# Tail of a hybrid attention and HGRN2 layer on 8 cores: values of attention from whole 32-bit operands, units reordered, norm in halves, merge by two heads

## The chip, the cores and the metric

The kernel runs on one Trainium2 chip, as one program on all 8 of its cores. Each core has TensorE (PE: matrix products, with weight loads PEld), VectorE (DVE), ScalarE (ACT), GpSimd (POOL) and SyncE (SP), which here issues every DMA. The metric is device time in microseconds of the slowest core; the median of several runs is given.

## The reference

One layer over 512 latent tokens and 256 context tokens, width 1024, in float32. What matters for the change is what follows the input projections:

```
w   = softmax(q1 k1^T) - lam * softmax(q2 k2^T)          # 8 heads, 768 keys
o_a = w @ v          with v = h @ W_v                    # attention
o_h = HGRN2 scan, forward + backward, values h @ W_i     # 8 heads, 128x128 state
ya  = rms(o_a) * subln_gain * 0.8 * silu(h @ W_zA)
yh  = rms(o_h) * hgrn_gain        * silu(h @ W_zH)
y   = (sigmoid(h @ W_gA) * (ya @ w_ba) + sigmoid(h @ W_gH) * (yh @ w_bh)) @ w_o
out = x + gate * y
```

## The kernel before

Each core owns 64 of the 512 latent tokens (TOK) and reads all 768. Weights come as units of 256 columns (1 MB, `UC`), in the order of the list `UNITS`. A unit is loaded by SP into a raw buffer (`RAW`, `wraw`), and most are then split into two parts that TensorE reads as fp32r: ACT writes the rounded upper part (`split_hi`, L840), then DVE or GpSimd the rest, unit minus upper part (`split_lo`, L1135 on DVE, L1508 on GpSimd). `lower_on_pool` names the units split on GpSimd: four of the 16 tail units. A product of such a unit (`product`, L454 and L455) is 16 instructions of 256 columns with the two parts of the tokens side by side in 128 rows; ACT copies it to `prod` (L857) and `join` (L508) adds the two parts of the tokens and transposes with the constant `sel`.

Values are never computed for all 768 tokens. `token_sums` (L439 to L441) first sums the token rows `hk` with the weights, for each block of 128 features: 8 rounds for the scan (weights `ATh`, `ATl`), 8 for attention (`wTh`, `wTl`). The values' weights come after. The scan's values (`scan_values`, L524, units i) take whole 32-bit weights and sums: the unit's 128x128 blocks are the stationary operand, 64 columns move, and the hardware carries each such product out as two instructions, 32 a unit. Attention's values (`attention_values`, L540, units v) take split weights and split sums: `sumA` upper by ACT (L1061), lower by DVE (`sum_low`, L1455), results through `prod_v` and a join of its own (L494).

The tail after the token sums, in TensorE's order: values v0 to v3; wbh0 to wbh3 (scan branch times `w_bh`); wba0 to wba3 (attention branch times `w_ba`); 16 products without a use (`keep_clock`, L781); wo0 to wo3. Beside it, for each branch: ACT squares and copies the values (L1082, L1083), TensorE sums squares over partitions (`norm_sums`, L776), ACT takes the root (L1087), DVE the reciprocal (L1440), the product with gain and root (L1441) and with z (L1442), ACT the upper part (L1092) and DVE the lower (L1449). The two branches meet in `mT` (L1475 to L1481). The last lines, L1489 and L1493, apply the gate and add `x`.

The order is written out by hand, once per engine, and each engine runs its list strictly in order. Engines meet through semaphores alone. SP's list is `UNITS`: ahead of each load it waits until the unit that was in the raw buffer before has been split or used, and everything behind that load waits too. The raw buffers are a ring of three, one more (`wraw_more`) and, once the token sums are done, `wraw_tail`. The split buffers of the tail are five (`wtail`).

Of the kernel before, what the change touches and what calls it, by code (L numbers as in the profile page):

```python
# [23 lines left out]
P = 128  # L24
D = 1024
# [42 lines left out]
TAIL = units_of("v", "wbh", "wba", "wo")  # L68
OWN = MOD + units_of("hq", "q", "zH", "zA", "gA", "gH") + TAIL
FINISHED = ("hq", "q", "zH", "zA", "gA", "gH", "gv", "i", "wbh", "wba", "wo")  # L70
# [57 lines left out]
UNITS += TAIL  # L128
# [3 lines left out]
PLAIN = [n for n, (m, u) in enumerate(UNITS) if m == "i"]  # L132
# [4 lines left out]
RAW = []  # L137
for _n, _unit in enumerate(UNITS):
    _t = _n - (len(UNITS) - len(TAIL))
    if _unit in MOD:  # L140
        RAW.append((0, 1, 2, RING)[_n % 4])
    elif _t >= 0 and _t % 4 == 3:
        RAW.append(RING if _t == 3 else RING + 1)
    else:
        RAW.append((_n - len(MOD) - max(_t, 0) // 4) % RING)
# [3 lines left out]
def lower_on_pool(m):  # L149

    what, u = UNITS[SPLIT[m]]
    if m >= FIRST_TAIL:
        return m - FIRST_TAIL in (2, 6, 8, 13)
    return False

LOWER = {True: [m for m in range(len(SPLIT)) if lower_on_pool(m)],
         False: [m for m in range(len(SPLIT)) if not lower_on_pool(m)]}


# [12 lines left out]
def hybrid_layer(nc, a, out):  # L174
    with ExitStack() as ctx:
# [5 lines left out]
        def place(name, shape, dt=F32, offset=None):  # L181
# [15 lines left out]
        HOWN = top[0]  # L197
        hown = place("hown", [P, KB, 2, TOK], F32R)
        prod_v = place("prod_v", [P, 2, 2 * UC], offset=HOWN)
# [49 lines left out]
        cum = place("cum", [P, KB_N + 1])  # L249
        raw2 = place("raw2", [P, 2, 2, 2 * UC], offset=scans)  # L250
# [16 lines left out]
        wraw += [place("wraw_more", [P, KB, UC], offset=A0 + 4096), wraw_tail]  # L267
# [22 lines left out]
        sumA = [place(f"sumA{k}", [P, HEADS, 2, TOK], F32R, offset=o) for k, o in enumerate(  # L290
            [KT + 4096 * i for i in range(4)] + [scans + 4096 * i for i in range(3)] + [HT + 40960])]
        sq = place("sq", [P, HO], offset=KT + 16384)
        root = place("root", [P, HO], offset=KT + 18432)
        oS = place("oS", [P, HO], offset=KT + 20480)
# [15 lines left out]
        raw_in = [sem(f"raw_in{i}") for i in range(RING + 2)]  # L310
        hi_ready, lo_pool, lo_dve = sem("hi_ready"), sem("lo_pool"), sem("lo_dve")
# [23 lines left out]
        sum_ready, sum_copied, sum_lower = sem("sum_ready"), sem("sum_copied"), sem("sum_lower")  # L335
# [37 lines left out]
        def lo_wait(eng, m):  # L373

            pool = lower_on_pool(m)
            eng.wait_ge(lo_pool if pool else lo_dve, LOWER[pool].index(m) + 1)

# [10 lines left out]
        def own_wait(eng, what):  # L388

            eng.wait_ge(joined, OWN.index((what, 3)) + 1)  # L390

# [3 lines left out]
        def _(sp):  # L395
# [7 lines left out]
            for n in range(len(UNITS)):  # L403
# [11 lines left out]
                if RAW[n] >= RING and n >= len(MOD):  # L415

                    sp.wait_ge(sum_ready, KB if RAW[n] == RING else 2 * KB)
# [17 lines left out]
        def _(pe):  # L435
# [50 lines left out]
            def join(what, u):  # L486
# [3 lines left out]
                if what == "v":  # L490
                    for cb in range(2):
                        j = 2 * u + cb
                        for part in range(2):
                            last = mm(ps[6][:, j * TOK:(j + 1) * TOK],  # L494
                                      prod_v[:, o % 2, (2 * cb + part) * P:(2 * cb + part + 1) * P], c["sel"],
                                      start=(part == 0), stop=(part == 1))
                    last.then_inc(joined, 1)
                    return
                if (what, u) == ("hq", 0):
                    pe.wait_ge(mod_final, 4)  # L500
                    pe.wait_ge(tables_in, 16)
                elif u == 0:
                    pe.wait_ge(own_free, FINISHED.index(what))

                dst = ps[6 if (what, u) == ("wo", 3) else 7]
# [22 lines left out]
            def attention_values(u):  # L528

                o = OWN.index(("v", u))  # L530
                m = split_index("v", u)
                lo_wait(pe, m)
                pe.wait_ge(prod_copied, o - 1)
                for cb in range(2):
                    dst = ps[3 + o % 2][:, cb * UC:(cb + 1) * UC].rearrange("p (a c) -> p a c", a=2)
                    for k in range(KB):
                        if u == 0 and cb == 0:

                            pe.wait_ge(sum_lower, k + 1)
                        last = mm(dst, sumA[k][:, 2 * u + cb, :, :].rearrange("p a t -> p (a t)"),  # L540
                                  split_buffer(m)[:, :, k, cb * P:(cb + 1) * P], start=(k == 0), stop=(k == KB - 1))
                last.then_inc(prod_ready, 1)
# [181 lines left out]
            def token_sums(d, n, wt_h, wt_l):  # L724
# [3 lines left out]
                if n >= KB + 2:  # L728
                    pe.wait_ge(sum_lower, n - KB - 1)
# [44 lines left out]
            def norm_sums(n):  # L774
                pe.wait_ge(o_copied, n + 1)
                mm(ps[2], ones[:], sq[:], start=True, stop=True).then_inc(oss_ready, 1)  # L776

            def keep_clock(n):

                for _ in range(n):  # L780
                    mm(ps[5], yAL[:, 0, :, :].rearrange("p a t -> p (a t)"),  # L781
                       yAL[:, 0:4, :, :].rearrange("p k a t -> p (k a t)"), start=True, stop=True)


# [6 lines left out]
            for d in range(KB):  # L791
# [3 lines left out]
                if d == 5:  # L795
                    norm_sums(0)

            for u in range(4):
                attention_values(u)
                if u > 0:  # L800
                    join("v", u - 1)
            join("v", 3)
            pe.wait_ge(yl_ready, 1)
            for u in range(4):
                product("wbh", u, lambda k: yHL[:, k, :, :].rearrange("p a t -> p (a t)"))
                if u == 0:
                    norm_sums(1)
                else:
                    join("wbh", u - 1)
            join("wbh", 3)  # L810
            for what, src, n in (("wba", yAL, 2), ("wo", mHL, 3)):
                if what == "wo":
                    keep_clock(16)
                pe.wait_ge(yl_ready, n)
                for u in range(4):
                    product(what, u, lambda k: src[:, k, :, :].rearrange("p a t -> p (a t)"))
                    if u > 0:
                        join(what, u - 1)
                join(what, 3)

        @block.scalar
        def _(act):
# [3 lines left out]
            def split_hi(m):  # L826
# [5 lines left out]
                if j == 1:  # L832

                    act.wait_ge(plain_used, len(PLAIN))
# [12 lines left out]
            def prod_copy(what, u):  # L847
# [5 lines left out]
                if what == "v":  # L853
                    dst, src = prod_v[:, o % 2, :], ps[3 + o % 2]
                else:
                    dst, src = prod[rows, o % 2, :], ps[3 + o % 2][rows, 0:UC]
                f(dst, src, ACT.Copy).then_inc(prod_copied, 1)  # L857
# [195 lines left out]
            def sum_copy(n):  # L1053
# [6 lines left out]
                else:  # L1060
                    f(sumA[n - KB][:, :, 0, :], ps[n % 2].rearrange("p (h t) -> p h t", h=HEADS),  # L1061
                      ACT.Copy).then_inc(sum_copied, 1)
# [13 lines left out]
            def branch_copy(n, bank):  # L1076

                if n == 0:
                    act.wait_ge(plain_used, len(PLAIN))
                else:  # L1080
                    own_wait(act, "v")
                f(sq[:], ps[bank], ACT.Square).then_inc(o_copied, 1)  # L1082
                f(oS[:], ps[bank], ACT.Copy)  # L1083

            def branch_root(n):
                act.wait_ge(oss_ready, n + 1)
                f(root[:], ps[2], ACT.Sqrt, scale=1.0 / P, bias=epsv[:, 0:1]).then_inc(oroot_ready, 1)  # L1087

            def upper(dst, src, n):

                act.wait_ge(y_ready, n)
                f(dst[:, :, 0, :], src[:].rearrange("p (k t) -> p k t", k=KB), ACT.Copy).then_inc(yh_ready, 1)  # L1092

            for d in range(KB):
                sum_copy(KB + d)
                if d == 2:
                    split_hi(FIRST_TAIL)
                elif d == 4:
                    branch_copy(0, 7)
                    split_hi(FIRST_TAIL + 1)  # L1100
                elif d == 5:
                    branch_root(0)
                    split_hi(FIRST_TAIL + 2)

            copies = {3: ["v0"], 4: ["v1"], 5: ["v2"], 6: ["v3"], 8: ["wbh1", "wbh2"], 9: ["wbh3"], 10: ["wba0"],
                      11: ["wba1"], 13: ["wba2", "wba3"], 15: ["wo0", "wo1", "wo2", "wo3"]}
            for j in range(3, len(TAIL)):
                split_hi(FIRST_TAIL + j)
                if j == 3:
                    upper(yHL, yH, 1)  # L1110
                elif j == 7:
                    branch_copy(1, 6)
                    prod_copy("wbh", 0)
                    branch_root(1)
                elif j == 9:
                    upper(yAL, yA, 2)
                for unit in copies.get(j, ()):
                    prod_copy(unit[:-1], int(unit[-1]))
                if j == 13:
                    upper(mHL, mT, 3)  # L1120

        @block.vector
        def _(dve):
# [6 lines left out]
            def split_lo(m):  # L1130
# [5 lines left out]
                                ALU.subtract).then_inc(lo_dve, 1)  # L1136

            def next_lo(*unit):
                m = split_index(*unit) + SLOTS
                if m < FIRST_TAIL and not lower_on_pool(m):  # L1140
# [297 lines left out]
            def branch_norm(n, dst, gain, z):  # L1438
# [275 lines left out]
```

## Time and profile before

| | us |
|---|---|
| median of 3 runs (lowest, highest) | 519.49 (518.97, 519.75) |
| profiled execution | 520.65 |
| its span, slowest core | 519.1 |
| spans of the 8 cores | 512.6 to 519.1 |
| PE busy | 476.7 (92%) |
| DVE, ACT, POOL busy | 331.3, 239.9, 88.4 |

The profile's page gives busy time by engine, the span in 40 slices, the DMA queues, the chain of work that ended last, and the costliest groups of instructions. A share of busy time is a mean over the whole kernel; the token sums and projections fill most of it, the tail is a ninth. A "releaser" is what ended an engine's idle time.

### The profile page before, as it was taken

To read this page: it belongs to the slowest core of one execution; us is meant where nothing else is said; L and a number is where in the kernel's file an instruction comes from. 1 tells how busy PE (TensorE), PEld (TensorE's weight loads), DVE (VectorE), ACT (ScalarE), POOL (GpSimd) and SP (SyncE) were. 2 spreads that over 40 slices of the span, in tenths; PEclk is the share of its full clock that TensorE was granted. 3 is DMA by queue.
4 is the path that set the end of the run, shared out by engine and by line. 5 is a ranking of instruction groups with operands and counts; after the bars stand their busy time and mean duration, and the time that the engine had idled before them with its cause. 6 is when DMAs were issued, how large, how long until landed. Compare 5 with 4: busy or idle time off the path is not lost.

```text
span 519.1 us, 8820 instructions; the slowest of 8 cores (512.6 to 519.1 us)
## 1 busy us (share of the span) xinstructions
PE 476.7 (92%) x3224; PEld 426.6 (82%) x3224; DVE 331.3 (64%) x480; ACT 239.9 (46%) x334; POOL 88.4 (17%) x84
## 2 busy tenths in 40 slices
PE   0996889799999999999999999998999999989777
PEld 0874569798998888989999999996888888879767
DVE  1668796857758798687385757475654212386964
ACT  2677556632444533454164544265332212558552
POOL 0100110000000000000469771324000000033330
PEclk9998999799999999999999999999999999989899
DMA  7997256544354424546304041300214042754660
GB/s 202 340 321 244 112 202 211 198 122 162 122 172 153 163 94 151 190 167 218 116 3 163 9 155 32 133 0 2 87 76 163 8 175 82 254 230 172 245 234 21
DMA packets 12745, 76.60 MB, mean 148 GB/s; under 512 B 1376, under 2 KB 1952, under 8 KB 5024
## 3 DMA queue, kind: packets, MB, share of 16 engines
q1 hardware_dynamic: 12704, 76.05, 42.6%
q8 instruction: 26, 0.43, 0.3%
q14 instruction: 15, 0.12, 0.1%
HBM read 75.79 MB, written 0.26 MB: 146 GB/s over the span
## 4 chain that ended last, share of the span: by engine, by line
PE 77%; DVE 8%; ACT 5%; issue 4%; DMA 3%; POOL 2%; ACTq 0%; DVEq 0%; SPq 0%; POOLq 0%
PE PS L439 15%; PE PS L440 14%; PE PS L441 14%; PE PS L454 5%; PE PS L455 5%; DVE wsplit L1135 3%; PE PS L605 3%; PE PS L524 3%; PE PS L508 2%; PE PS L748 2%; ACT wsplit L840 2%; PE PS L595 2%; PE PS L540 2%; PE PS L594 2%; DMA xt<-tokens 2%
## 5 line engine op out<-in xcount | busy, mean ns | idle before, releaser
L1135 DVE TENSOR_TENSOR wsplit<-wraw,wsplit 128x2048 fp32r<-128x2048 f32 (+1 forms) x57 | 115.0, 2026 | 43.0 <-ACT wsplit L840 41.4
L840 ACT ACTIVATE wsplit<-wraw 128x2048 fp32r<-128x2048 f32 (+1 forms) x58 | 97.2, 1678 | 7.6 <-DMA wraw<-w_units 7.6
L439 PE MATMUL PS<-hT,wsplit 128*128 128x512 f32 (+1 forms) x192 | 71.0, 370 | 2.4 <-DVE hT L1178 2.1
L441 PE MATMUL PS<-hT,wsplit 128*128 128x512 f32 (+1 forms) x192 | 69.0, 359 | 0.0
L440 PE MATMUL PS<-hT,wsplit 128*128 128x512 f32 (+1 forms) x192 | 69.0, 359 | 0.0
L439 PE MATMUL PS<-wsplit,hT 128*128 128x256 f32 x192 | 55.3, 288 | 0.0
L441 PE MATMUL PS<-wsplit,hT 128*128 128x256 f32 x192 | 54.3, 283 | 0.0
L440 PE MATMUL PS<-wsplit,hT 128*128 128x256 f32 x192 | 54.3, 283 | 0.0
L454 PE MATMUL PS<-wsplit,hown 128*128 128x256 f32 x192 | 47.1, 285 | 1.6 <-POOL hown L1522 1.6
L455 PE MATMUL PS<-wsplit,hown 128*128 128x256 f32 x192 | 46.1, 280 | 0.0
L439 PEld LDWEIGHTS PS<-hT,wsplit 128*128 128x128 f32 x192 | 37.0, 193 | 8.8 <-issue 3.8
L440 PEld LDWEIGHTS PS<-hT,wsplit 128*128 128x128 f32 x192 | 37.1, 193 | 5.4 <-issue 0.5
L441 PEld LDWEIGHTS PS<-hT,wsplit 128*128 128x128 f32 x192 | 36.9, 192 | 5.4
L454 PEld LDWEIGHTS PS<-wsplit,hown 128*128 128x128 f32 x192 | 36.2, 188 | 2.3 <-issue 2.0
L439 PEld LDWEIGHTS PS<-wsplit,hT 128*128 128x128 f32 x192 | 36.8, 191 | 0.3
L440 PEld LDWEIGHTS PS<-wsplit,hT 128*128 128x128 f32 x192 | 36.8, 192 | 0.0
L441 PEld LDWEIGHTS PS<-wsplit,hT 128*128 128x128 f32 x192 | 36.8, 192 | 0.0
L455 PEld LDWEIGHTS PS<-wsplit,hown 128*128 128x128 f32 x192 | 36.1, 188 | 0.2
L986 ACT ACTIVATE raw<-PS 128x512 f32<-128x512 f32 x12 | 7.2, 599 | 50.7 <-PE PS L441 37.2
L1312 DVE TENSOR_REDUCE ssn<-raw 128x8 f32<-128x512 f32 x12 | 8.2, 686 | 32.3 <-ACT raw L987 32.3
L508 PE MATMUL PS<-small,prod 128*128 128x64 f32 x144 | 21.7, 276 | 6.9 <-ACT prod L857 6.4
L605 PE MATMUL PS<-rms_diag,xt 128*128 128x128 f32 x96 | 14.9, 323 | 14.2 <-DVE rms_diag L1185 14.0
(250 smaller groups left out, 1031.7 us busy)
## 6 DMA issues: line engine op xcount, KB each, us to landing
wraw<-w_units SPq DMA_DIRECT2D x54, 1024.0 KB, 5.8
wraw<-w_f SPq DMA_DIRECT2D x8, 512.0 KB, 3.5
wraw<-w_b SPq DMA_DIRECT2D x8, 512.0 KB, 3.4
xt<-tokens SPq DMA_DIRECT2D x3, 1024.0 KB, 13.7
wraw_more<-w_units SPq DMA_DIRECT2D x3, 1024.0 KB, 8.6
wraw_tail<-w_units SPq DMA_DIRECT2D x3, 1024.0 KB, 7.7
small<-small SPq DMA_DIRECT2D x1, 705.5 KB, 6.5
xo<-x_own SPq DMA_DIRECT2D x1, 256.0 KB, 5.0
```

The source lines that it names most:

```text
L439: mm(dst, xh, yh, start=first, stop=False)
L440: mm(dst, xh, yl, start=False, stop=False)
L441: return mm(dst, xl, yh, start=False, stop=last)
L454: mm(dst, both(k), split_buffer(m)[:, 0, k, :], start=(k == 0), stop=False)
L455: last = mm(dst, both(k), split_buffer(m)[:, 1, k, :], start=False, stop=(k == KB - 1))
L508: last = mm(dst[:, j * TOK:(j + 1) * TOK], prod[:, o % 2, cb * P:(cb + 1) * P], c["sel"], start=True, stop=True)
L524: last = mm(ps[7][:, o], wraw[RAW[n]][:, k, cb * P:(cb + 1) * P], sumH[:, k, o], start=(k == 0), stop=(k == KB - 1))
L540: last = mm(dst, sumA[k][:, 2 * u + cb, :, :].rearrange("p a t -> p (a t)"), split_buffer(m)[:, :, k, cb * P:(cb + 1) * P], start=(k == 0) ...
L594: mm(dst, kf[:, s, f_at[t]], qdec[:, s, 0, :], start=True, stop=False)
L605: last = mm(two(b)[:, k * P:(k + 1) * P], xt[:, t, k * P:(k + 1) * P], rms_diag[:, t, :], start=True, stop=True)
L840: f(split_buffer(m)[:, 0, :, 0:w], raw_unit(n), ACT.Copy).then_inc(hi_ready, 1)
L1135: v.tensor_tensor(s[:, 1, :, 0:w], raw_unit(n), s[:, 0, :, 0:w].bitcast(F32), ALU.subtract).then_inc(lo_dve, 1)
```

## The change

- Attention's values take the form of the scan's: whole weights from the raw buffer, whole sums (`sumA` is one plain tensor), results straight into two banks, no split, no `prod_v`, no join. `sum_low` is gone.
- TensorE computes wbh0 ahead of the values of attention, between the token sums and v0, and joins it behind v0. The other wbh units follow the values.
- The norm of attention is taken in halves of four heads (`attention_norm`, `attention_square`, `attention_root`, `attention_branch`), the first while the values of the second are computed. The copies of the values to `oS` are gone: DVE reads PSUM.
- The merge is done by units of two heads (`merge`, `merged_upper`, `merged_lower`), and wo0 and wo1 begin with the part that is there. `keep_clock` is gone.
- Nothing of the tail is split on GpSimd; DVE takes all 12 lower parts that remain.
- The order of loads becomes v0, wbh0, v1, v2, wbh1, v3, wbh2, wbh3, wba, wo. A new raw buffer `wraw_scan` holds wbh0, wbh1, wbh2, wbh3, wba1 and wo2 one after the other; v0 goes to `wraw_more`, wba0 and wo1 to `wraw_tail`, the rest to the ring.

The core of the diff:

```diff
+UNITS += [("v", 0), ("wbh", 0), ("v", 1), ("v", 2), ("wbh", 1), ("v", 3), ("wbh", 2), ("wbh", 3)]
+UNITS += units_of("wba", "wo")
+PLAIN = [n for n, (m, u) in enumerate(UNITS) if m in ("i", "v")]
+HOME = {("v", 0): RING, ("wba", 0): RING + 2, ("wba", 1): RING + 1, ("wo", 1): RING + 2, ("wo", 2): RING + 1}
+HOME.update({_unit: RING + 1 for _unit in units_of("wbh")})
-        return m - FIRST_TAIL in (2, 6, 8, 13)
...
 def attention_values(u):
-                        last = mm(dst, sumA[k][:, 2 * u + cb, :, :].rearrange("p a t -> p (a t)"),
-                                  split_buffer(m)[:, :, k, cb * P:(cb + 1) * P], start=(k == 0), stop=(k == KB - 1))
+                        if u == 0 and cb == 0:
+                            pe.wait_ge(sum_copied, KB + k + 1)
+                        last = mm(ps[HALF_BANK[u // 2]][:, at], wraw[RAW[n]][:, k, cb * P:(cb + 1) * P], sumA[:, k, o],
+                                  start=(k == 0), stop=(k == KB - 1))
...
 TensorE, behind the token sums
+            tail_product("wbh", 0)
+            attention_values(0)
+            join("wbh", 0)
+            attention_values(1)
+            attention_values(2)
+            attention_norm(0)
+            attention_values(3)
+            tail_product("wbh", 1, 0, 4)
+            attention_norm(1)
+            tail_product("wbh", 1, 4, KB)
+            tail_product("wbh", 2)
+            join("wbh", 1)
+            tail_product("wbh", 3)
+            join("wbh", 2)
+            tail_product("wba", 0)
+            join("wbh", 3)
+            tail_product("wba", 1)
+            join("wba", 0)
+            tail_product("wba", 2)
+            join("wba", 1)
+            tail_product("wba", 3)
+            join("wba", 2)
+            tail_product("wo", 0, 0, 4)
+            join("wba", 3)
+            tail_product("wo", 1, 0, 4)
+            tail_product("wo", 0, 4, KB)
+            tail_product("wo", 1, 4, KB)
+            tail_product("wo", 2)
+            join("wo", 0)
+            join("wo", 1)
+            tail_product("wo", 3)
+            join("wo", 2)
+            join("wo", 3)
...
 ScalarE, from the attention sums on
             for d in range(KB):
                 sum_copy(KB + d)
                 if d == 2:
+                    tail_hi("wbh", 0)
                 elif d == 4:
+                    scan_square()
+                    tail_hi("wbh", 1)
                 elif d == 5:
+                    scan_root()
+                elif d == 6:
+                    scan_upper()
+                    tail_hi("wbh", 2)
+            tail_hi("wbh", 3)
+            prod_copy("wbh", 0)
+            tail_hi("wba", 0)
+            attention_square(0)
+            tail_hi("wba", 1)
+            attention_root(0)
+            attention_square(1)
+            attention_upper(0)
+            attention_root(1)
+            prod_copy("wbh", 1)
+            tail_hi("wba", 2)
+            prod_copy("wbh", 2)
+            attention_upper(1)
+            tail_hi("wba", 3)
+            prod_copy("wbh", 3)
+            tail_hi("wo", 0)
+            prod_copy("wba", 0)
+            tail_hi("wo", 1)
+            prod_copy("wba", 1)
+            merged_upper(0)
+            prod_copy("wba", 2)
+            merged_upper(1)
+            tail_hi("wo", 2)
+            prod_copy("wba", 3)
+            merged_upper(2)
+            merged_upper(3)
+            tail_hi("wo", 3)
+            for u in range(4):
+                prod_copy("wo", u)
...
 VectorE
+            tail_lo("wbh", 0)
+            tail_lo("wbh", 1)
+            scan_branch()
+            scan_lower()
+            tail_lo("wbh", 2)
+            tail_lo("wbh", 3)
+            tail_lo("wba", 0)
+            attention_branch(0)
+            tail_lo("wba", 1)
+            attention_lower(0)
+            attention_branch(1)
+            attention_lower(1)
+            tail_lo("wba", 2)
+            tail_lo("wba", 3)
+            scan_gated()
+            tail_lo("wo", 0)
+            merge(0)
+            merge(1)
+            merged_lower(0)
+            tail_lo("wo", 1)
+            merged_lower(1)
+            merge(2)
+            merge(3)
+            merged_lower(2)
+            merged_lower(3)
+            tail_lo("wo", 2)
+            tail_lo("wo", 3)
...
+            def attention_branch(i):
+                at = half_columns(i)
+                dve.wait_ge(oroot_ready, 2 + i)
+                link(v.reciprocal(root[:, at], root[:, at]))
+                link(v.scalar_tensor_tensor(yA[:, at], ps[HALF_BANK[i]][:, 0:HO // 2], gAs[:, 0:1], root[:, at],
+                                            ALU.mult, ALU.mult))
+                v.tensor_tensor(yA[:, at], yA[:, at], zg["zA"][:, at], ALU.mult).then_inc(y_ready, 1)
+            def merge(u):
+                at = unit_columns(u)
+                dve.wait_ge(joined, OWN.index(("wba", u)) + 1)
+                link(v.tensor_tensor(mT[:, at], ps[UNIT_BANK[u]][:, 0:P], zg["gA"][:, at], ALU.mult))
+                v.tensor_tensor(mT[:, at], mT[:, at], mH[:, at], ALU.add).then_inc(y_ready, 1)
```

`tail_hi` and `tail_lo` are `split_hi` and `split_lo` of the named unit. `scan_branch`, `scan_upper` and `scan_lower` do for the scan what L1440 to L1442, L1092 and L1449 did, `scan_gated` what L1475 did.

## Rows read from the trace of the kernel before

**Rows 1.** Spans and mean granted clock of the cores.
```profile
core 1: 516.5 us, clock 0.973
core 2: 519.1 us, clock 0.980
```

**Rows 2.** Busy time by stretch, core 2: us, PE, PEld, DVE, ACT, POOL, clock, DMA.
```profile
460.00:480.00 20.00, 17.87 (x132) 16.94 (x131) 14.24 (x10) 15.65 (x16) 4.58 (x1) 0.91 0.58 215
480.00:500.00 20.00, 16.46 (x125) 16.07 (x124) 16.43 (x9) 12.32 (x14) 5.69 (x2) 0.91 0.77 268
```

**Rows 3.** Chain of work that ended last: start, us, what.
```profile
438.75 3.52 PE PS L524 x32
...
457.00 3.56 DVE yH L1441
...
467.40 0.84 PE PS L494 x8
468.24 1.96 PE PS L540 x16
...
479.54 3.35 DVE root L1440
482.99 2.67 DVE yA L1441
...
501.25 2.80 DVE mT L1481
...
505.56 0.50 issue
```

**Rows 4.** TensorE in order of time: start, duration, line, operands, [idle before].
```profile
459.39 0.87 PE L540 MATMUL PS<-wsplit,sumA 128*128 128x256 f32 x6
462.09 0.35 PE L540 MATMUL PS<-wsplit,sumA 128*128 128x256 f32 x1 [1.83 <-DVE sumA L1455]
...
474.78 0.37 PE L454 MATMUL PS<-wsplit,yHL 128*128 128x256 f32 x1
...
487.59 0.96 PE L508 MATMUL PS<-small,prod 128*128 128x64 f32 x4 [2.85 <-ACT prod L857]
...
506.07 0.36 PE L454 MATMUL PS<-wsplit,mHL 128*128 128x256 f32 x1 [2.08 <-DVE mHL L1449]
...
515.46 0.63 PE L508 MATMUL PS<-small,prod 128*128 128x64 f32 x4 [0.29 <-ACT prod L857]
```

**Rows 5.** GpSimd in order of time, its first split of the tail.
```profile
455.39 4.61 POOL L1508 TENSOR_TENSOR wsplit<-wraw,wsplit 128x2048 fp32r<-128x2048 f32 x1 [98.99 <-ACT wsplit L840]
```

**Rows 6.** Groups by line and shape: count, busy us, mean ns, idle before.
```profile
L840 ACT ACTIVATE wsplit<-wraw 128x2048 fp32r<-128x2048 f32 x8 | 15.2, 1906 | 0.0
L1135 DVE TENSOR_TENSOR wsplit<-wraw,wsplit 128x2048 fp32r<-128x2048 f32 x7 | 16.0, 2289 | 4.6 <-ACT wsplit L840 4.6
L1368 DVE SCALAR_TENSOR_TENSOR qu<-qr,vecs,qroot 128x512 f32<-128x512 f32 x1 | 0.8, 751 | 0.1
L1442 DVE TENSOR_TENSOR yH<-yH,zH_out 128x512 f32<-128x512 f32 x1 | 0.7, 692 | 0.1
L1493 DVE TENSOR_TENSOR mT<-mT,xo 128x128 f32<-128x128 f32 x1 | 0.3, 292 | 0.1
```

**Rows 7.** Loads: SP's issue at 460.07; landings of single issues; core 0's.
```profile
460.07 0.33 SPq L418 DMA_DIRECT2D wraw<-w_units  x1
...
wraw<-w_units SPq DMA_DIRECT2D x1, 1024.0 KB, 4.8
...
wraw<-w_units SPq DMA_DIRECT2D x1, 1024.0 KB, 5.3
...
wraw_tail<-w_units SPq DMA_DIRECT2D x1, 1024.0 KB, 8.6
...
DMA to landing us min/median/max: 5.8/7.0/12.3
```

**Rows 8.** Busy time and clock in one stretch of 2 us.
```profile
488.00:490.00 2.00, 2.00 (x11) 2.00 (x11) 2.00 (x1) 1.24 (x1) 0.00 (x0) 0.50 0.63 262
```

More of the change, by code:

```diff
@@ L249, in hybrid_layer @@
         cum = place("cum", [P, KB_N + 1])
+        wraw_scan = place("wraw_scan", [P, KB, UC], offset=scans)
         raw2 = place("raw2", [P, 2, 2, 2 * UC], offset=scans)
@@ L489, in join @@
                 pe.wait_ge(prod_copied, o + 1)
[L490 to L498, printed above, removed]
                 if (what, u) == ("hq", 0):
@@ L501, in join @@
                     pe.wait_ge(tables_in, 16)
+                elif what == "wba":
+                    for cb in range(2):
+                        last = mm(ps[UNIT_BANK[u]][:, cb * TOK:(cb + 1) * TOK], prod[:, o % 2, cb * P:(cb + 1) * P],
+                                  c["sel"], start=True, stop=True)
+                    last.then_inc(joined, 1)
+                    return
                 elif u == 0:
                     pe.wait_ge(own_free, FINISHED.index(what))
-                dst = ps[6 if (what, u) == ("wo", 3) else 7]
+                dst = ps[2 if (what, u) == ("wo", 3) else 7]
                 for cb in range(2):
@@ L795, in _ @@
                 if d == 5:
[L796 to L809, printed above, removed]
-            join("wbh", 3)
[L811 to L819, printed above, removed]
+                    scan_norm()
+            tail_product("wbh", 0)
[13 more added lines that the diff above has]
+            tail_product("wba", 0)
+            join("wbh", 3)
+            tail_product("wba", 1)
[15 more added lines that the diff above has]
+            join("wo", 3)
         @block.scalar
@@ L852, in prod_copy @@
                     act.wait_ge(joined, o - 1)
[L853 to L857, printed above, removed]
+                f(prod[rows, o % 2, :], ps[3 + o % 2][rows, 0:UC], ACT.Copy).then_inc(prod_copied, 1)
             act.wait_ge(small_in, 16)
@@ L1096, in _ @@
                 if d == 2:
-                    split_hi(FIRST_TAIL)
+                    tail_hi("wbh", 0)
                 elif d == 4:
-                    branch_copy(0, 7)
-                    split_hi(FIRST_TAIL + 1)
+                    scan_square()
+                    tail_hi("wbh", 1)
                 elif d == 5:
[L1102 to L1120, printed above, removed]
+                    scan_root()
[31 more added lines that the diff above has]
+                prod_copy("wo", u)
         @block.vector
@@ L1472, in _ @@
-            lower(yAL, yA, 2)
-            split_lo(first + 9)
-            own_wait(dve, "wbh")
-            v.tensor_tensor(mH[:], ps[7], zg["gH"][:], ALU.mult).then_inc(own_free, 1)
-            for j in (10, 11, 12):
-                split_lo(first + j)
-            own_wait(dve, "wba")
-            link(v.tensor_tensor(mT[:], ps[7], zg["gA"][:], ALU.mult))
-            dve.sem_inc(own_free, 1)
-            v.tensor_tensor(mT[:], mT[:], mH[:], ALU.add).then_inc(y_ready, 1)
-            lower(mHL, mT, 3)
@@ L1587, in _ @@
                                 ALU.subtract).then_inc(ATl_ready, 1)
-            for m in range(FIRST_TAIL, len(SPLIT)):
-                if lower_on_pool(m):
-                    split_lo(m)
 def core_order(r):
```

220 lines of the change are left out of this document (114 added, 106 removed).

## Prediction

> **What bounds the kernel now.** I read first the spans of the cores [rows 1]: core 2 ends last, at 519.1 us, 2.6 us behind core 1, so it sets the time (core 5 ends with it). The profiled execution took 520.65 us, 1.55 more than its span and 1.16 more than the median of the runs, 519.49. I sum against the 519.1 us span of core 2 and subtract the gain from the median.
>
> Second, busy time by stretch [rows 2]. The reader is to see that TensorE is full to 460 us and no longer after it (17.9 and 16.5 us in two stretches of 20): up to the end of the token sums nothing but TensorE matters, and the change touches nothing there that TensorE waits for. Its DVE lowers of the sums and its copy of `o` go, but only from idle time. So the case lies in the last 59.7 us, from 459.39, where the values of attention begin [rows 4], to 519.1.
>
> Third, the chain of waits in that stretch [rows 3]. It changes engines all the time: root, reciprocal and `yH` on DVE, splits of weights, `yA`, `mT`. Four DVE pieces there are much longer than their kind: `yH` 3.56, `yA` 2.67, `mT` 2.80, and a split of 3.97 where 2.29 is usual [rows 3, 6]. Each lies over one of the four GpSimd splits of some 4.6 us; the first of them ends at 460.00 [rows 5], and `yH` 0.55 us behind it.
>
> **The change, part by part.** I follow core 2's times forward.
>
> *Values of attention.* Before: 4 products of 16 instructions at 0.12 us (1.96) and 4 joins of 0.84, 11.2 us [rows 3]. After: 4 units of the form of L524, 32 instructions each, 3.52 us [rows 3]; 14.1 us. TensorE gets 2.9 us more. Off ACT go 4 splits (1.91 each [rows 6]), 4 `prod_v` copies and 2 copies of `o`; off DVE and POOL 4 lower parts; off DVE also 8 lowers of sums. On paper this frees more than it costs, but only where those engines are late.
>
> *The first branch.* The root stays at 453.4 and the reciprocal ends at 456.9. `yH` without GpSimd takes 0.75 (the same form at L1368 [rows 6]), and the product with z 0.69: 458.5 instead of 461.3. ACT's upper part ends at 459.2, the lower part at 459.95, TensorE starts wbh0 at about 460.1 and ends it at 462.1, then values 0 until 465.6.
>
> *One buffer for four units.* Here I expect a new wait. All of wbh0 to wbh3, then wba1, are loaded into `wraw_scan`, each only once the unit before it has been split by DVE. wbh2 has landed by 457.2 (issued when DVE has split wbh1, at about 452.4, as a load of before that landed 4.8 later [rows 7]), but is split on ACT only behind `scan_upper` (459.2 to 461.0), and by DVE until 463.4. SP issues wbh3 at 463.5 (SP passed a wait 0.07 us after its GpSimd split in a like place, 460.00 to 460.07 [rows 5, 7]). wba0 goes out 0.4 behind it. The first of such a pair landed after 5.3 us, the second after 8.6 [rows 7]; so wbh3 is there at 468.8. ACT stands at its upper part all that time, and the copy of product wbh0 is queued behind it: split until 470.7, copy 471.1. TensorE has `join("wbh", 0)` ahead of values 1, so it idles from 465.6 to 471.2, 5.6 us, where the old order had idle gaps of 1.8 and 2.9 [rows 4]. The join after a stall took 0.96 busy, 0.74 until the next product [rows 4]; values 1 and 2 end at 479.0, the half norm (0.45) at 479.4.
>
> *Which of two ends last.* ACT takes the first half root only behind the upper part of wba1. That is a second turn of the same buffer: DVE splits wbh3 until 473.1, load issued 473.2, landed 5.3 later at 478.5, ACT until 480.5, root half (0.45 for 256 columns, an estimate from the 0.7 for 512 by the slope of the DVE rows) 481.0. The TensorE way gives 479.9. So the root, call it T = 481.0, is set by the buffer and not by TensorE. Before, the reciprocal of `yA` began at 479.54 [rows 3]: the change is 1.5 us late here.
>
> *From T to the end,* DVE is the engine that does not rest. Halves: reciprocal 1.75, product from PSUM 0.45, product with z 0.42, links and hand-overs 0.3: 2.9 each. By the rows, columns cost 1.04 ns and each instruction some 0.16 us [rows 6] (0.69 for 512, 0.29 for 128; 6.5 a column for the reciprocal). After T: first half 2.9; wba1 2.2 (splits follow each other at 2.2) 5.1; lower 0.35; second half 2.9, 8.35; upper and lower 1.0, 9.3; wba2 and wba3 4.4, 13.7; `mH` 0.7; wo0 2.2, 16.7; merges 0 and 1 at 0.7 each, 18.1; lower 0.3; wo1 2.2; lower 0.3, 20.9. TensorE needs 0.5 to start again after DVE (505.56 to 506.07 [rows 3, 4]), 4 instructions 0.5, join of wba3 0.4: 22.3. Merge 3 0.8, upper and lower 0.65: 23.75. wo2 2.2: 25.95; wo3 28.15. TensorE: 0.5 to start, wo2 1.9, two joins 0.75, wo3 1.95: 31.05, and the last join begins 0.85 later (the one before it 0.55, and the idle 0.29 ahead of the last [rows 4]): T + 31.9 = 512.9. TensorE has values 3, wbh1 to wba3 (7 products of 1.95), 6 joins of 0.36 and the second half norm done by T + 19.4, ahead of DVE's 20.9, so there TensorE waits for DVE.
>
> The end behind the last join is as before, 519.1 − 515.46 = 3.65: 516.55. Gain 519.1 − 516.55 = 2.55 us.
>
> *Checked the other way.* wbh0 and the values are done late: 482.5, when only three wbh units remain, against 474.8 before with four [rows 4]. That is 5.7 us lost (7.7 less one unit of 2). Won are: GpSimd's overlaps on DVE (1.9 in `yA`, 2.1 in `mT` and 1.7 in a split; `yH`'s 2.8 counts only for the start), the low-clock stretch of 1.7 us before wba, and the gap from the last wba join to wo, about 500 to 506.07 [rows 4], which merging by units shrinks to about 2. `keep_clock` goes with it; its 16 instructions lay in that gap and cost nothing.
>
> *Unseen costs, bounded.* The landings of the two turns: 4.8 each (the earliest on core 2) makes it 1.0 faster; 8.6 each, 6.6 slower [rows 7]; I take 5.3, the row with a like pair. Product from PSUM with a scalar of 256 columns: between 0.42 and half of 3.55 (1.8); nearest is L1368 in kind, so 0.45; both ends differ by 2.7 for two halves. TensorE's 64-column units after the stall: between no loss and doubling at the lower clock for one stretch, 0 to 1.7 us, or two, 3.4; I take at most the 1.1 that the buffer's way hides.
>
> *A rule of the skill.* The row: behind the gap of 2.9 us that ended at 487.59 the granted clock was 0.50 from 488 to 490, 1.2 instead of 2.4 GHz, with 11 TensorE instructions in 2 us [rows 8]. Each of the two stretches of 20 us, one with the gap of 1.8 and one with that of 2.9, has a mean of 0.91 [rows 2]: 0.09 x 20 / 0.5, or 3.6 us at the lower level. The Trainium skill ("TensorE: Matmul & The Clock Gate", What's actually happening) says that the throttled state is the default and that activity releases it, which speaks against a change that puts a 5.6 us stall ahead of the values; by it TensorE's way would be the later one. What that comes to is worked out as a rival, from the rows.
>
> **The rivals.** *The low clock decides.* A low stretch of 3.4 us (the 3.6 less the rounding of 0.91) costs 1.7 us of work. One puts values 2 and the norm at 481.1, the root at 481.8: gain 1.8, still in my range. Two make it T = 483.4: 518.95, gain 0.15. For it: the stall is the longest of the tail. Against: each gap of before brought one such stretch and not two [rows 2], and part of the low clock may fall into the idle time itself.
>
> *The buffer's loads come late: slower.* The two turns lie in series on the way to the root of the slowest core. With one at 8.6 and one at 6.5, T = 485.5: 521.05, 1.95 slower; median 521.4. The point is where the two landings sum to 13.15 instead of 10.6. For it: on core 0 none of 12 loads landed before 5.8, with median 7.0 [rows 7]. Against: core 0 ends 3.8 us ahead of core 2 and can lose that much first, and at 473 hardly another load is in flight.
>
> *More comes back.* Both loads at 4.8 (T = 480.0) and the two TensorE restarts on wo's path at 0.1 instead of 0.5: gain 2.55 + 1.0 + 0.8 = 4.35, median 515.1. For it: nothing in the tail then hurries DVE. Against: 0.5 is what the one such place shows [rows 3].
>
> **How the numbers follow.** Forecast (gain 1.5 to 3.6, 515.9 to 518.0): 0.50, likeliest 519.49 − 2.55 = 516.9. More back (below 515.9): 0.17. Low clock decides (518.0 to 520): 0.17. Late loads, slower: 0.16. The range from 514.8 to 519.9 leaves about 0.2 out, mostly above. What a measurement can tell from no change is 0.2%, 1.04 us, so faster means below 518.45: 0.50 + 0.17 + a part of the low-clock case, 0.07 = 0.74; same 0.12; slower 0.14.
>
> **What would show it.** Right: TensorE idle for 5 to 6 us ahead of the first join of wbh, ended by the copy of `prod`, which follows a wsplit on ACT that waited for a load; DVE above 0.8 busy from the first half root to the splits of wo3; no DVE product above 1 us apart from the reciprocals; wo's first product some 6 us earlier than 506.07 and then waiting for DVE. Wrong: no such gap (then T is earlier and the gain above 4), values of attention longer than 3.6 us a unit, a span of cores 0, 1, 6 or 7 above core 2's, or the token sums ending at another time than 459.4 on core 2.

## The result

The changed kernel is slower. Its median is 529.17 us (527.78 the lowest of four runs), that of the kernel before, run beside it, 519.23: ratio 1.018 (95% interval 1.0145 to 1.0211). The forecast was 516.9. Some executions of each of these kernels, here one of four with 546.62 us, fall into a slower state in which the cores of one die show a lower clock; medians are of all executions, the ratios and intervals of the others alone. The profiled execution took 528.82 us, 1.5 more than the span of its slowest core.

Spans and clock of the fastest and the slowest core of after, to be held against [rows 1]:

```profile
core 6: 521.2 us, clock 0.964
core 7: 527.3 us, clock 0.958
```

All eight cores have a mean clock of 0.958 to 0.964, where core 2 of before had 0.980. So I read the windows of the tail next (core 7: us, PE, PEld, DVE, ACT, POOL, clock, DMA), the same stretches as [rows 2]:

```profile
460.00:480.00 20.00, 14.91 (x92) 14.83 (x92) 6.88 (x3) 6.77 (x7) 0.00 (x0) 0.68 0.45 162
480.00:500.00 20.00, 20.00 (x100) 19.64 (x100) 7.95 (x8) 4.90 (x8) 0.00 (x0) 0.56 0.50 186
500.00:520.00 20.00, 18.52 (x153) 17.93 (x153) 17.38 (x20) 12.97 (x18) 0.00 (x0) 1.00 0.33 127
```

From 480 to 500 TensorE is busy for all 20 us and does 100 instructions, where in the next 20 us it does 153 in 18.5. DVE, which the forecast has as the engine that never rests, is busy 8 us of 20. TensorE in order of time, core 7 (start, duration, line, operands, idle before):

```profile
460.08 0.36 PE L800 MATMUL PS<-wsplit,yHL 128*128 128x256 f32 x1 [0.76 <-DVE yHL L1509]
...
462.05 3.68 PE L540 MATMUL PS<-sumA,wraw_more 128*128 128x64 f32 x32
470.74 1.08 PE L510 MATMUL PS<-small,prod 128*128 128x64 f32 x4 [5.01 <-ACT prod L884]
471.62 13.86 PE L540 MATMUL PS<-sumA,wraw 128*128 128x64 f32 x64
485.27 1.17 PE L780 MATMUL PS<-sq,ones 128*128 128x256 f32 x2
486.23 6.93 PE L540 MATMUL PS<-sumA,wraw 128*128 128x64 f32 x32
```

The first unit of 32 instructions takes 3.68 us. Then comes the idle time of 5.01 us, and the three units behind it (a row of two, x64, and a row of one) take 6.93 each. ACT on the same core shows what the join waited for:

```profile
468.30 1.91 ACT L871 ACTIVATE wsplit_w<-wraw_scan 128x2048 fp32r<-128x2048 f32 x1 [6.88 <-DMA wraw_scan<-w_units]
470.12 0.37 ACT L884 ACTIVATE prod<-PS 128x256 f32<-128x256 f32 x1
...
486.83 0.48 ACT L1123 ACTIVATE root<-PS,vecs 128x256 f32<-128x256 f32 x1 [5.90 <-PE PS L780]
```

And the windows of core 7 around it:

```profile
408.50:418.50 10.00, 10.00 (x91) 9.96 (x90) 1.11 (x2) 1.58 (x3) 0.00 (x0) 1.00 0.26 86
...
466.00:468.00 2.00, 0.00 (x0) 0.00 (x0) 0.00 (x0) 0.00 (x0) 0.00 (x0) 0.75 1.00 422
...
474.00:476.00 2.00, 2.00 (x11) 2.00 (x11) 1.11 (x1) 0.00 (x0) 0.00 (x0) 0.50 0.85 319
...
490.00:492.00 2.00, 2.00 (x11) 2.00 (x11) 2.00 (x2) 0.00 (x0) 0.00 (x0) 0.50 0.00 0
...
496.00:498.00 2.00, 2.00 (x13) 2.00 (x12) 1.50 (x1) 0.72 (x3) 0.00 (x0) 0.57 0.94 373
498.00:500.00 2.00, 2.00 (x20) 2.00 (x19) 1.17 (x3) 2.00 (x3) 0.00 (x0) 1.00 0.98 401
```

The granted clock falls to its lower level, 1.2 GHz, while TensorE waits, and stays there beside 27 us of a fully busy TensorE (2.00 of 2.00 us in each stretch), of which 20 are the 64-column units. It comes back at 497.7 (the 0.57 of 496 to 498), 4.8 us after the 256-column products of wbh1 began at 492.92. Earlier, 10 us of 64-column products without idle time (408.5 to 418.5, two units of the scan in the same form among them) ran at 1.00. This is the theory, call it A: **an idle gap beside units of 64 columns costs the clock for all that follow, since they don't bring it back here; the wider products behind them do.** The rival, B: a long run of such units is slow by itself at this place, whatever comes before, or the time is lost behind the values (the load of wba1, ACT's order, merging). One thing these kernels can't tell apart: the units multiply whole float32 operands, each product as two instructions, and the wider products multiply split fp32r ones, so "64 columns" below stands for this form as a whole.

### The profile page after: what moved, and what is told of

Its sections match the earlier page's. It is cut to its first block, busy times and chain, and to the rows that moved or that the text cites. A ratio compares the mean times of both kernels' runs of the same rounds, so it can differ in the third digit from the quotient of the medians.

```text
span 527.3 us, 8839 instructions; the slowest of 8 cores (521.2 to 527.3 us)
## 1 busy us (share of the span) xinstructions
PE 485.4 (92%) x3242; PEld 436.5 (83%) x3242; DVE 319.1 (61%) x485; ACT 230.6 (44%) x330; POOL 69.9 (13%) x80
## 4 chain that ended last, share of the span: by engine, by line
PE 81%; DVE 5%; ACT 5%; issue 4%; DMA 2%; POOL 1%; POOLq 1%; ACTq 0%; DVEq 0%; SPq 0%
PE PS L443 15%; PE PS L444 14%; PE PS L445 14%; PE PS L458 4%; PE PS L459 4%; PE PS L540 4%; PE PS L605 3%; PE PS L526 3%; PE PS L510 3%; DVE wsplit L1197 2%; PE PS L800 2%; PE PS L801 2%; PE PS L746 2%; ACT wsplit L871 2%; PE PS L595 2%
## 5 line engine op out<-in xcount | busy, mean ns | idle before, releaser
L1197 DVE TENSOR_TENSOR wsplit<-wraw,wsplit 128x2048 fp32r<-128x2048 f32 (+1 forms) x51 | 101.2, 1995 | 38.0 <-ACT wsplit L871 36.5
L871 ACT ACTIVATE wsplit<-wraw 128x2048 fp32r<-128x2048 f32 (+1 forms) x51 | 84.0, 1648 | 5.9 <-DMA wraw<-w_units 5.7
L445 PE MATMUL PS<-wsplit,hT 128*128 128x256 f32 x192 | 54.3, 283 | 0.0
L444 PE MATMUL PS<-wsplit,hT 128*128 128x256 f32 x192 | 54.3, 283 | 0.0
L510 PE MATMUL PS<-small,prod 128*128 128x64 f32 x128 | 19.5, 278 | 8.7 <-ACT prod L884 8.2
```

The lines of the kernel that those rows point to most:

```text
L444: mm(dst, xh, yl, start=False, stop=False)
L445: return mm(dst, xl, yh, start=False, stop=last)
L510: last = mm(dst[:, j * TOK:(j + 1) * TOK], prod[:, o % 2, cb * P:(cb + 1) * P], c["sel"], start=True, stop=True)
L871: f(split_buffer(m)[:, 0, :, 0:w], raw_unit(n), ACT.Copy).then_inc(hi_ready, 1)
L1197: v.tensor_tensor(s[:, 1, :, 0:w], raw_unit(n), s[:, 0, :, 0:w].bitcast(F32), ALU.subtract).then_inc(lo_ready, 1)
```

## The experiments

All are compared with the kernel before on the same chip, whose median was 519.78 (e1 to e4), 520.14 (e5 to e8) and 520.21 (e9, e10). The useless products are of 512 columns, into a bank of PSUM that nothing needs at that time; their result isn't used.

**e1 and e3: useless products in the stall, or behind it.**

```
e1:  attention_values(0)
   + keep_clock(20)
     join("wbh", 0)
e3:  join("wbh", 0)
   + keep_clock(16)
     attention_values(1)
```

> The stall of TensorE ahead of the first join of wbh (465.7 to 470.7 us in the changed kernel) is filled with 20 products of 512 columns whose result nobody reads, about 4.9 us; nothing else changes, so the copy it waits for comes no earlier. Theory A: the idle stretch lets the clock fall, and units of 64 columns do not bring it back. Then the clock stays at 1.00, values 1 to 3 take 3.5 us each instead of 6.9, the first half root is set by the split of wba1 at about 481, and the time is 516.5 to 518.5 us, 2% below the changed kernel. Theory B: the run of 64-column units lets it fall by itself: the clock goes to 0.50 within values 1 to 3 all the same, and the time is 523 to 529. Theory C (the clock is not the cause, the late copy is): the time stays at 528 to 529, since the copy is as late as before.

Measured: 529.74 us, ratio 1.0186 (1.0154 to 1.0218). The expected time was missed, and why is in the cores. The 20 products didn't fill the stall on all of them. Cores 0 and 1 of e1's profiled execution, TensorE in order of time:

```profile
464.39 4.83 PE L807 MATMUL PS<-yHL 128*128 128x512 f32 x20
469.67 0.63 PE L510 MATMUL PS<-small,prod 128*128 128x64 f32 x4 [0.46 <-ACT prod L890]
470.14 7.31 PE L540 MATMUL PS<-sumA,wraw 128*128 128x64 f32 x64
...
465.51 4.81 PE L807 MATMUL PS<-yHL 128*128 128x512 f32 x20
472.91 0.63 PE L510 MATMUL PS<-small,prod 128*128 128x64 f32 x4 [2.59 <-ACT prod L890]
473.38 13.40 PE L540 MATMUL PS<-sumA,wraw 128*128 128x64 f32 x64
```

Core 0 (upper three rows) idles 0.46 us and takes 7.31 for two units; core 1 idles 2.59 and takes 13.40. It is so on all: the four even cores idle 0.36 to 0.47 us, keep 1.00 and end at 510.9 to 514.0; the four odd ones idle 1.66 to 2.59, fall to 0.50 and end at 524.8 to 528.0. On these four the clock falls 1.0 to 1.8 us behind the end of the gap, with TensorE at work again, and no longer in the idle time as in after. Within one run, from the start of values 0 (460.90 on core 0, 462.02 on core 1) to the end, it is 53.1 us on the one and 66.0 on the other. Windows of core 1:

```profile
470.00:472.00 2.00, 0.32 (x2) 0.00 (x0) 0.00 (x0) 1.53 (x1) 0.00 (x0) 1.00 0.89 377
472.00:474.00 2.00, 1.09 (x10) 1.12 (x10) 1.51 (x1) 1.72 (x3) 0.00 (x0) 0.97 0.04 16
...
476.00:478.00 2.00, 2.00 (x11) 2.00 (x11) 1.24 (x1) 0.00 (x0) 0.00 (x0) 0.50 0.40 115
```

> The stall stays; behind the join of wbh0 and ahead of values 1 come 16 products of 512 columns without a use. Theory A: they bring the clock back to 1.00 after 3 to 5 us at 0.50; they cost 6 to 8 us, and values 1 to 3 take 3.5 us each and save 10 us: 524 to 527 us, 2 to 5 below the changed kernel, though work is added. Theory D (a long idle stretch is followed by a long low stretch, whatever runs in it): the clock stays at 0.50 until about 497 and the added products cost 7.8 us at that level: 535 to 538 us.

Measured: 523.11 us, ratio 1.0063 (1.0039 to 1.0088). The stall stays, work is added behind it, and the kernel is 6 us faster than after, just below the 524 to 527 expected. Core 1 of e3 (TensorE idled 5.16 us until 464.06, the useless products run from 464.90):

```profile
464.00:466.00 2.00, 1.94 (x7) 1.78 (x8) 1.92 (x1) 1.46 (x1) 0.00 (x0) 0.50 0.00 0
466.00:468.00 2.00, 2.00 (x6) 1.55 (x5) 1.44 (x1) 0.46 (x1) 0.00 (x0) 0.50 0.39 66
468.00:470.00 2.00, 2.00 (x8) 1.61 (x7) 0.85 (x1) 0.00 (x0) 0.00 (x0) 0.73 1.01 426
470.00:472.00 2.00, 2.00 (x18) 1.89 (x16) 0.00 (x0) 0.00 (x0) 0.00 (x0) 1.00 0.08 33
```

Four to five microseconds of 512-column products, and the clock is back at 1.00, for good: the 64-column units behind them take 7.25 for two. B falls here: the same units at the same place run at either speed, by what came before.

**e5: twelve more useless products.** `keep_clock(20)` of e1 becomes `keep_clock(32)`.

> As e1_warm_stall, where four cores still idled for 1.7 to 2.6 us ahead of the first join of wbh and those alone fell to 0.50, but with 32 products of 512 columns without a use in the stall instead of 20 (7.9 us, longer than the longest stall of 7.3 in the changed kernel). Theory A (idle time beside 64-column units lets the clock fall, and such units do not bring it back): no core idles above 0.5 us there, none falls, and though TensorE does 12 more useless products the time is 516 to 520 us, 2% below both the changed kernel and e1_warm_stall. Theory B (14 us of 64-column units fall by themselves on some cores): some cores fall as before, 527 to 530 us.

Measured: 518.75 us, ratio 0.9975 (0.9963 to 0.9988), 11 us under e1. TensorE of core 5, one of those that fell in e1:

```profile
464.64 7.55 PE L807 MATMUL PS<-yHL 128*128 128x512 f32 x32
472.10 0.63 PE L510 MATMUL PS<-small,prod 128*128 128x64 f32 x4
472.57 7.31 PE L540 MATMUL PS<-sumA,wraw 128*128 128x64 f32 x64
```

No core falls beside the values. With the clock kept, at the price of a wait that is as long as before, the change is 0.25% faster than the kernel before. That is half of the gain that was forecast (1.3 us of 2.55).

**e2: the cause of the stall taken away.** ACT copies the product before it waits for the load.

```
-  tail_hi("wbh", 3)
   prod_copy("wbh", 0)
+  tail_hi("wbh", 3)
```

> One edit: ACT copies product wbh0 ahead of the upper part of wbh3 instead of behind it, so TensorE does not stall and does nothing more. Values 0 to 3 are then one run of 14 us of 64-column units at the higher clock. Theory A: no low stretch before the half norms; the second half norm then waits for ACT, which stands at wba1's upper part until about 481; the time is 516 to 518.5 us. Theory B: the clock falls within the 14 us, the time is 520 to 527. Theory C (late loads bound the rest whatever the clock does): 525 or more.

Measured: 519.34 us, ratio 0.9994 (0.9979 to 1.0008): 10 us better than after, and just above the 518.5 expected at most. The 5 us of idle are gone and a second stall comes forth, at the first half norm. TensorE of core 7:

```profile
463.68 0.61 PE L510 MATMUL PS<-small,prod 128*128 128x64 f32 x4
464.13 7.31 PE L540 MATMUL PS<-sumA,wraw 128*128 128x64 f32 x64
473.12 0.67 PE L780 MATMUL PS<-sq,ones 128*128 128x256 f32 x2 [1.68 <-ACT sq L1119]
473.62 5.49 PE L540 MATMUL PS<-sumA,wraw 128*128 128x64 f32 x32
```

ACT's square stands behind the split of wba0, whose load lands at 470.6. Behind the gap of 1.68 the unit takes 5.49 instead of 3.68, the clock having fallen on the way.

**e4, e6: squares and roots ahead of the splits on ACT.** Built on e2; e4 puts both roots, the second square and the upper part ahead of wba1's split, and DVE's half of that split behind the second branch. e6 puts the first square ahead of wba0's split too.

```
e4 - tail_hi("wba", 1)
     attention_root(0)
     ...
     attention_root(1)
   + tail_hi("wba", 1)
e6 + attention_square(0)
     tail_hi("wba", 0)
   - attention_square(0)
```

> As e2_copy_first, and besides ACT takes both half roots, the second squares and the first upper part of attention ahead of the upper part of wba1, and DVE splits wba1 behind the second half of the branch. Theory A with my reading that the first half root is held by wba1's load: the first half root moves from about 481 to 474, and the end follows by 5 to 8 us: 509 to 513 us. If instead DVE's own queue or TensorE's products set the end, it gains less than 2 us on e2_copy_first.

> As e4_root_first, and ACT takes the first squares of attention ahead of the upper part of wba0, whose load they waited behind; in e4_root_first TensorE idled 1.2 to 1.6 us there on four of eight cores (the profiled one), and the fall to 0.50 behind it came on two of them. Theory A: no idle above 0.5 us between wbh0 and the second half norm, no low stretch there on any core, spans of 505 to 511 us, median 510 to 513.5 us. Theory B (the run of 64-column units falls by itself): low stretches on some cores remain and the time stays at 515 to 518.

Measured: e4 517.26 us, ratio 0.9957 (0.9944 to 0.9971); e6 517.24, ratio 0.9935 (0.9913 to 0.9957). Both are faster than before, and both missed their expectation. In e4 the gap at the half norm (1.23 to 1.64 us) is left on cores 1, 2, 4 and 7: on 1 and 4 the clock falls for 10.2 us, on 2 and 7 it doesn't. From the start of values 0 to the end, core 0 (no gap, no late load) needs 49.3 us, core 1 (fell) 54.9, and core 7 (didn't fall) 54.3: there TensorE idles 1.19, 1.31, 0.50 and 1.41 us ahead of four later joins, behind ACT splits that wait for loads. So the remainder has two causes of about 5 us each, the clock on some cores and the loads on others, and taking one away leaves the slowest core where it was. My expectation had only the first. In e6 that gap is gone on all, and another of 2.3 to 2.7 us stands at the join of wbh1 on cores 1, 4 and 6, where ACT waits for wba1's load. Core 1 of e6:

```profile
462.00:476.00 14.00, 14.00 (x125) 13.95 (x125) 4.53 (x3) 4.46 (x4) 0.00 (x0) 1.00 0.42 152
...
480.00:482.00 2.00, 0.19 (x2) 0.00 (x0) 1.75 (x1) 1.46 (x1) 0.00 (x0) 1.00 1.01 299
482.00:484.00 2.00, 1.13 (x5) 1.17 (x6) 1.88 (x3) 0.72 (x2) 0.00 (x0) 0.67 0.93 283
484.00:486.00 2.00, 2.00 (x11) 2.00 (x11) 1.23 (x1) 1.68 (x1) 0.00 (x0) 0.50 0.92 270
```

Fourteen microseconds, nearly all of it 64-column units with no idle between, stay at 1.00: that ends what was left of B. The gap at 480 to 483 lowers the clock as well (core 6 too, core 4 not), but 256-column products follow, and it is back within 3.4 to 6.8 us.

**e8: what merging by two heads is worth.** e6 with every merge waiting for all four joins of wba, the join of wba3 ahead of wo, and ACT's copies of wba2 and wba3 ahead of its first merged upper part.

> e6_square_first with the merge made whole again in effect: each of the four merges waits for all four wba joins, and TensorE joins wba3 ahead of wo. What merging by two heads is worth is the difference to e6_square_first: I expect 2.5 to 4.5 us, since TensorE then idles through two merges, an upper and a lower part and DVE's split ahead of them. Against it: if DVE's order of splits sets wo's start anyway, less than 1 us.

Measured: 521.15 us, ratio 1.0016 (1.0001 to 1.0032), by the ratios 4.2 us over e6, as expected. This part of the change brings what it was counted for. The wait that returns is on wo's first products (core 1 of e8, TensorE):

```profile
494.40 0.36 PE L800 MATMUL PS<-wsplit_w,mHL 128*128 128x256 f32 x1 [1.74 <-DVE mHL L1538]
...
496.81 0.55 PE L800 MATMUL PS<-wsplit_w,mHL 128*128 128x256 f32 x1 [1.69 <-DVE mHL L1538]
```

**e7: only the splits off GpSimd.** The kernel before, its four GpSimd splits of the tail done by DVE, in their places of DVE's list.

```
-  return m - FIRST_TAIL in (2, 6, 8, 13)
+  return False
...
```

> The kernel before with one part of the change: DVE takes the four lower parts of the tail that GpSimd took (wbh's neighbours in their places of the order, 2.29 us each against 4.6). DVE gets 9.2 us of work and gets rid of the 8.5 us that its own instructions were longer by beside GpSimd's. By the trace yA ends 2.8 us earlier, the first product of wba 1.2 and the merge 1.3: 517.3 to 519 us, 0.1 to 0.4% below before. If DVE's queue is what sets the tail before, it is not below.

Measured: 520.11 us, ratio 0.9998 (0.9983 to 1.0014): no gain, a miss. Core 0 of e7, DVE in order of time:

```profile
482.15 0.75 DVE L1441 SCALAR_TENSOR_TENSOR yA<-oS,vecs,root 128x512 f32<-128x512 f32 x1
...
485.60 2.29 DVE L1135 TENSOR_TENSOR wsplit_w<-wraw,wsplit_w 128x2048 fp32r<-128x2048 f32 x1
```

`yA` takes 0.75 instead of the 2.67 of [rows 3], but the split that GpSimd did beside it now stands behind it on DVE, and TensorE idles 2.20 us for it, until 488.14. DVE has all 16 lower parts of the tail here; in the change it has 12, as many as before, since the values need none.

**e9, e10: other homes for the loads.** The four wbh units and wba1 share one raw buffer in after. Here wbh3 goes to the second free buffer, wba1 to the ring, and so on.

```
-HOME = {("v", 0): RING, ("wba", 0): RING + 2, ("wba", 1): RING + 1, ("wo", 1): RING + 2, ("wo", 2): RING + 1}
-HOME.update({_unit: RING + 1 for _unit in units_of("wbh")})
+HOME = {("v", 0): RING, ("wbh", 0): RING + 1, ("wbh", 1): RING + 1, ("wbh", 2): RING + 1, ("wbh", 3): RING + 2,
+        ("wba", 0): RING + 1, ("wo", 0): RING + 1, ("wo", 1): RING + 2}
```

e9 is e6 with this, e10 is after with this alone.

> e6_square_first with other raw buffers: wbh3 goes to wraw_tail (free at the end of the token sums) instead of waiting for wbh2's split, wba0 and wo0 to wraw_scan, wo1 to wraw_tail, wba1 to wba3, wo2 and wo3 to the ring as values 1 to 3 leave it. In e6_square_first no core fell beside 64-column units, but TensorE still idled 2.3 to 2.7 us ahead of the join of wbh1 on three cores, since ACT waited for wba1's load, and again 0.4 to 1.7 us at four later joins. Theory: these idle times are loads that start late; wba1 starts 4 us earlier and the waits go: spans 503 to 509 us, median 508.5 to 513. Rival: the loads are as late in their new places since they now crowd, or DVE's splits set the end: 515 to 518.

> The changed kernel with the raw buffers of e9_loads alone and no change to any engine's order. The load of wbh3 starts about 3 to 4 us earlier, so ACT's copy of product wbh0 comes earlier and TensorE's stall ahead of its join shrinks from 5 to 7.3 us to 1.5 to 4 us. Theory A: an idle time of this length beside 64-column units still lets the clock fall on most cores and the units hold it at 0.50: the slowest core decides, 523 to 529 us. Rival (only the length of the stall counts, one us for one us): 516 to 521 us.

Measured: e9 513.79 us, ratio 0.987 (0.9854 to 0.9887), the best version, 1.3% faster than before, though just above the 513 expected at most; the slowest core ended at 512.3. No core idles over 0.5 us beside the values. What is left are gaps at later joins, as on core 4, where the copy on ACT stands behind a split that waited for a load:

```profile
485.34 0.63 PE L510 MATMUL PS<-small,prod 128*128 128x64 f32 x4 [1.20 <-ACT prod L884]
489.79 0.63 PE L500 MATMUL PS<-small,prod 128*128 128x64 f32 x4 [1.86 <-ACT prod L884]
```

e10: 527.16 us, ratio 1.0132 (1.0111 to 1.0152). The loads alone cut the stall from 5.0 to 7.3 us over the cores to 0.95 to 2.42, and the time by only 2. Cores 7 and 1 of e10, TensorE:

```profile
462.94 0.63 PE L510 MATMUL PS<-small,prod 128*128 128x64 f32 x4 [1.20 <-ACT prod L884]
463.41 7.31 PE L540 MATMUL PS<-sumA,wraw 128*128 128x64 f32 x64
...
467.71 1.08 PE L510 MATMUL PS<-small,prod 128*128 128x64 f32 x4 [1.38 <-ACT prod L884]
468.58 13.86 PE L540 MATMUL PS<-sumA,wraw 128*128 128x64 f32 x64
```

Seven of eight cores fell, for 20 to 27 us; core 7 didn't. From the start of values 0 it needs 52.2 us (458.06 to 510.3), core 1 needs 62.8 (462.65 to 525.4). Six cores idled 0.95 to 1.38 us; the one that kept its clock was at 1.20, in their middle. So the length of the gap alone doesn't say whether the clock falls; what else decides stays open. What the stall costs depends on the clock. Where it falls, both count: from the start of values 0 the seven fallen cores need 58.2 to 62.8 us, all eight of after 64.5 to 66.5, in the mean 4.9 less for stalls that are 4.5 shorter. In the time it is only 2, since the slowest core (1) begins its values at 462.65 and has one of the two longest ways. Where the clock is kept, the length costs little: core 0 of e1, with 5.1 us of useless products and idle time ahead of the join, needs 53.1, and core 7 here, with 1.20 of idle time, 52.2. And e5 against e1, with the wait as long as before, brought 11.

## Why the prediction was wrong

**Right, within 0.7 us:** everything up to the first join. Forecast for core 2 and measured on core 7: wbh0 starts 460.1 and 460.08, values 0 start at 462.1 and 462.05, the load of wbh3 is there at 468.8 and 468.3, the copy's end 471.1 and 470.49, idle 5.6 and 5.01. The stall, its cause and its chain (buffer, load, ACT's order, copy, join) are as written. That the clock times agree too is partly luck: core 2 itself began wbh0 at 456.25 (its token sums ended 3.9 us before the forecast's 459.4) and ended at 523.5, so two more of the prediction's signs of being wrong came, and another core took its place at about 460. Merging by units brings about what was counted (e8). No DVE product but the reciprocals is above 0.75 us once GpSimd is out.

**The step that failed** is the size of the low clock behind that stall. I took "at most the 1.1 that the buffer's way hides", and in the rival a low stretch of 3.4 us once or twice. On core 7 it lasted some 31 us, from 467.0 to 497.7. The 3.4 came from [rows 2] and [rows 8], where 256-column products follow the gap (in [rows 8] TensorE does 11 instructions in 2 us, and in [rows 2] the stretch as a whole is back at a mean of 0.91), and I carried it over to a place where 64-column units follow. The warning was there: the same prediction noted that the units are of another form. By my own list, "values of attention longer than 3.6 us a unit" shows it wrong, and they took 6.93.

In the terms of the sum, core 7 against the forecast:

- T, the end of the first half root, 487.31 instead of 481.0: 6.3 us. Values 1 and 2 took 13.65 on the path instead of 7.04. TensorE and not the buffer set T: ACT's root waited 5.90 us for the norm, while wba1 had been split since 480.93. So the question of the two turns of the buffer, on which a rival of 0.16 hung, decided nothing.
- From T to the last join 36.3 us (523.62) instead of 31.9: 4.4 us. I had TensorE's work up to the join of wba2 done at T + 19.4, ahead of DVE's 20.9. It was done at 511.65, T + 24.3: values 3 at the lower level cost 3.4, wbh1 some 1.5. So in this part TensorE was the bound, and DVE wasn't. The 24.3 is 3.4 past DVE's 20.9, of the 4.4; from there to the last join it took 12.0 instead of 11.0, and that 1.0 isn't explained. (The terms listed for the 19.4, from 479.4 on, add up to 19.8, which is T + 18.2; as DVE's 20.9 was later, the forecast doesn't change.)
- Behind the last join 3.68 instead of 3.65.

Together 10.7: 516.55 and the 527.3 of the span. But for the 1.0, both misses are one, at two places.

**The rivals.** "The low clock decides" names the mechanism and has the wrong size, by which it still ended at no change. The slower side I gave to late loads, at 0.16; it was the wrong mechanism for it. The sentence of the Trainium skill ("TensorE: Matmul & The Clock Gate", What's actually happening), that the throttled state is the default and that activity releases it, pointed to the right place. The trace agrees in that the clock fell in the idle time of 5.01 us; of the release it shows less, as 20 us of the busy 64-column units didn't bring it back and the 256-column products did. I priced it from a row with such products behind it.

**GpSimd.** I counted 5.7 us won from its overlaps with DVE. The shorter products are real. What they are worth in the change no run shows: e7 takes GpSimd out of the kernel before and wins nothing (0.9998), but there four more splits stand on DVE, one of them on the path, and in the change they don't.

## What to carry to other kernels

A gap in front of 64-column products of whole float32 operands had another price here than one in front of 256-column ones of split operands: look at what TensorE does behind it, in windows of 2 us with the granted clock beside the instruction count, before a price of one place is used at another. Put copies, squares and roots that TensorE waits for ahead of splits that wait for a load, and don't lead loads that follow each other closely through one buffer. If a gap beside such units must stay, fill all of it: in e1 the part left open cost the whole price on half of the cores.

## What the runs showed of the hardware

- Units of 64 columns over whole 32-bit operands keep TensorE busy 2.00 of 2.00 us at either level of the clock, and where no idle time stood ahead of them they kept the level: 14 us at 1.00 (e6). Once at 0.50 they stayed there for some 20 us, until other products followed (after, e10). The same 32 instructions take 3.68 us or 6.93.
- Idle times of 0.95 to 2.62 us ahead of such units brought the clock down on 16 of 21 cores that had one (e1, e2 and e4, e10), in some only up to 2.1 us behind the gap. Not on the others: 1.20 us in e10, 1.55 and 1.60 in e2, 1.23 and 1.36 in e4. The lengths overlap.
- Behind such a fall the clock was back 3.0 to 5.6 us after 512-column products began (e3, eight cores), and 2.3 to 4.8 us after the 256-column ones of wbh1 did (after, eight cores).
